# Two transposes of the convolution branch by DMA instead of TensorE, convolution taps issued earlier, last pass reordered

### Which function is being tuned?

```python
def layer(x, conv_hist, ...):
    h = rmsnorm(x, g_mix)
    z = h @ w_in + b_in                       # 1024 -> 4096: a_lin, a_gate, u, v, g_a, g_b
    g_a = jax.nn.sigmoid(z[..., o:o + D_MODEL])
    g_b = jax.nn.sigmoid(z[..., o + D_MODEL:o + 2 * D_MODEL])
    glu = a_lin * jax.nn.sigmoid(a_gate)      # 512 channels
    xc = jnp.concatenate([conv_hist.astype(glu.dtype), glu], axis=1)
    yc = depthwise_causal(xc, w_dw, b_dw)     # 31 taps
    y_a = jax.nn.silu(layernorm(yc, ln_a_g, ln_a_b)) @ w_a_out + b_a_out
    vn = layernorm(v, ln_v_g, ln_v_b)
    y_b = (u * spatial_gating(vn, w_s, b_s)) @ w_b_out
    x = x + (g_a * y_a + g_b * y_b) @ w_o
    h2 = rmsnorm(x, g_ffn)
    gu = h2 @ w_ffn_in                        # 1024 -> 2 x 2816
    x = x + (jax.nn.silu(gu[..., :D_FF]) * gu[..., D_FF:]) @ w_ffn_out
    return x, new_conv, vn
# y = rmsnorm(x, g_final)
```

### Which lines change?

From pass 1 on (`t > 0`) the convolved channels `ycsb` are brought to rows in `yctm` by four `dma_start_transpose` on ScalarE's queue, issued after ga tile 3 (`y_to_rows`); after ga tile 5 ScalarE takes the roots, normalises the four tiles in place in SBUF, and issues four more DMA transposes back to `sa` (`y_rows`); the Silu then works in SBUF. The statistics are taken from SBUF, ahead of the spatial gating's additions on VectorE. TensorE's `yt` and `sa` groups stay in pass 0 alone, two of them to a PSUM bank. The tap schedule in the FFN is moved ahead (16 taps a stage instead of 14, 100 and 116 instead of 90 and 108 in the output stages). The blocks fo01 and fo11 are kept in pass 0 instead of pass 2. In the last pass w_o's first two tiles go together by contraction block, fo1 goes tile by tile, each tile's final norm and store follow its addition, and the stores are halved and issued from SP.

```diff
--- before.py
+++ after.py
@@ -313,9 +319,11 @@
             order += [("gb", m, i) for i in range(4) for m in M]
             if t == 0:
                 order += [("xT", m, i) for m, i in tiles(1)]
-            order += [("yt", m, i) for m, i in T2]
+            if t == 0:
+                order += [("yt", m, i) for m, i in T2]
             order += [("gb", m, i) for i in range(4, 8) for m in M]
-            order += [("sa", m, i) for m in M for i in range(4)]
+            if t == 0:
+                order += [("sa", m, i) for m in M for i in range(4)]
             order += [("bo", m, c) for c in range(8) for m in M]
             order += [("ao", m, c) for c in range(8) for m in M]
             if more:
...
@@ -334,7 +342,14 @@
             if t == 0 and NIT > 2:
                 order += [("xT", m, i) for m, i in tiles(2)]
             order += [("fo1", m, i) for m, i in T2]
-        PLACE = {key: g for g, key in enumerate(order)}
+
+        PLACE, HOLD = {}, []
+        for key in order:
+            second = key[0] in ("yt", "sa") and key[2] % 2 == 1
+            if not second:
+                HOLD.append([])
+            HOLD[-1].append(key)
+            PLACE[key] = len(HOLD) - 1
         assert len(PLACE) == len(order)
         CNT = {}
         _seen = {}
...
@@ -353,8 +368,17 @@
             g = PLACE[stage, m, i]
             if g < 8:
                 return None
-            key = order[g - 8]
+            key = HOLD[g - 8][-1]
             return ev_[key[0]], CNT[key]
+
+        def half(stage, m, i):
+
+            return slice(512 * (i % 2), 512 * (i % 2) + 512)
+
+        def pair_ends(stage, m, i):
+
+            keys = HOLD[PLACE[stage, m, i]]
+            return len(keys) if keys[-1] == (stage, m, i) else 0
 
 
         HSEQ = [key for key in order if key[0] in ("xT", "hT2")]
...
@@ -394,7 +418,7 @@
 
             if name in ("fu0", "fu1", "fu2", "fu3", "fu4"):
                 return min(1, NIT - 1)
-            if name in ("fg1", "fg3", "fo01", "fo11"):
+            if name in ("fg1", "fg3"):
                 return min(2, NIT - 1)
             return -1 if name in ("a_gate", "a_lin", "v") else 0
 
...
@@ -566,16 +590,15 @@
 
             def conv_rows(t):
 
-                if t == 0:
-                    pe.wait_ge(ev_["conv"], cnt("conv", ITERS[0][-1], 3))
-                else:
-                    pe.wait_ge(s_cvp, TAPS * t)
+                pe.wait_ge(ev_["conv"], cnt("conv", ITERS[0][-1], 3))
                 for m, i in tiles(t):
                     b = take_bank("yt", m, i)
                     for cc in range(4):
-                        ins = pe.transpose(out=psb(b)[:, cc * 128:(cc + 1) * 128],
+                        a = half("yt", m, i).start + cc * 128
+                        ins = pe.transpose(out=psb(b)[:, a:a + 128],
                                            in_=ycsb[:, cc, tcol(m, i)], identity=ident_b[:])
-                    ins.then_inc(pe_["yt"], 1)
+                    if pair_ends("yt", m, i):
+                        ins.then_inc(pe_["yt"], pair_ends("yt", m, i))
 
             def v_groups(t):
 
...
@@ -674,18 +697,22 @@
                 if t == 0:
                     for m, i in tiles(1):
                         to_hT("xT", m, i)
-                conv_rows(t)
+                if t == 0:
+                    conv_rows(t)
                 gb_groups(t, 1)
 
-                pe.wait_ge(ev_["yt"], cnt("yt", *tiles(t)[-1]))
-                for m in M:
+                if t == 0:
+                    pe.wait_ge(ev_["yt"], cnt("yt", *tiles(t)[-1]))
+                for m in M if t == 0 else []:
                     for cc in range(4):
                         b = take_bank("sa", m, cc)
                         for i in range(nt(m)):
-                            ins = pe.transpose(out=psb(b)[:, i * 128:(i + 1) * 128],
+                            a = half("sa", m, cc).start + i * 128
+                            ins = pe.transpose(out=psb(b)[:, a:a + 128],
                                                in_=yctm[:, SLOTS[m][i], cc * 128:(cc + 1) * 128],
                                                identity=ident_b[:])
-                        ins.then_inc(pe_["sa"], 1)
+                        if pair_ends("sa", m, cc):
+                            ins.then_inc(pe_["sa"], pair_ends("sa", m, cc))
 
                 Wb = weights(t, "b_out")
                 pe.wait_ge(ev_["sgu"], cnt("sgu", *tiles(t)[-1]))
...
@@ -697,7 +724,10 @@
                                             rhs=ybin[:, kc, cols(m)], start=(kc == 0), stop=(kc == 3))
                         ins.then_inc(pe_["bo"], 1)
                 Wa = weights(t, "a_out")
-                pe.wait_ge(ev_["sa"], cnt("sa", M[-1], 3))
+                if t == 0:
+                    pe.wait_ge(ev_["sa"], cnt("sa", M[-1], 3))
+                else:
+                    pe.wait_ge(s_sil, 4 * t)
                 for c in range(8):
                     for m in M:
                         b = take_bank("ao", m, c)
...
@@ -710,8 +740,23 @@
                     gate_groups(t + 1, weights(t, "a_gate"))
                 W0 = weights(t, "wo0")
                 W1 = weights(t, "wo1")
-                pe.wait_ge(s_mg, 8 * (ORD[M[-1]] + 1))
-                for m, i in tiles(t):
+                if t + 1 < NIT:
+                    pe.wait_ge(s_mg, 8 * (ORD[M[-1]] + 1))
+                    together = []
+                else:
+
+                    together = tiles(t)[:2]
+                    banks = [take_bank("wo", m, 2 * i + h) for m, i in together for h in range(2)]
+                    for kc in range(8):
+                        pe.wait_ge(s_mg, 8 * ORD[M[-1]] + kc + 1)
+                        for a, (m, i) in enumerate(together):
+                            for h in range(2):
+                                ins = pe.matmul(psf(banks[2 * a + h]), lhsT=h_now[:, kc, tcol(m, i)],
+                                                rhs=(W1 if h else W0)[:, kc, :], start=(kc == 0),
+                                                stop=(kc == 7))
+                                if kc == 7:
+                                    ins.then_inc(pe_["wo"], 1)
+                for m, i in tiles(t)[len(together):]:
                     for h in range(2):
                         b = take_bank("wo", m, 2 * i + h)
                         W = W0 if h == 0 else W1
...
@@ -749,6 +794,16 @@
                     st = "fo%d" % h
                     for m, i in T2:
                         take_bank(st, m, i)
+                    if h == 1 and t == NIT - 1:
+
+                        Wq = [weights(t, "fo1%d" % q) for q in range(3)]
+                        for m, i in T2:
+                            for j in range(NJ):
+                                ins = pe.matmul(psf(bank(st, m, i)), lhsT=RR[:, j, tcol(m, i)],
+                                                rhs=Wq[j // 8][:, j % 8, :], start=(j == 0),
+                                                stop=(j == NJ - 1))
+                            ins.then_inc(pe_[st], 1)
+                        continue
                     for q in range(3):
                         W = weights(t, "fo%d%d" % (h, q))
                         nk = 8 if q < 2 else 6
...
@@ -835,9 +890,31 @@
             def yc_normal(m, i):
                 k = SLOTS[m][i]
                 act.wait_ge(s_lnb[1], tcnt(m, i))
-                act.activation(out=yctm[:, k, :], in_=psb(bank("yt", m, i))[:, 0:512],
+                act.activation(out=yctm[:, k, :], in_=psb(bank("yt", m, i))[:, half("yt", m, i)],
                                func=AF.Identity, scale=lr[:, 1, k:k + 1],
                                bias=lnb[:, 1, k:k + 1]).then_inc(ev_["yt"], 1)
+
+            def y_to_rows(t):
+
+                for cc in range(4):
+                    act.wait_ge(s_cvp, TAPS * (t - 1) + 4 * (KW - 1) + cc + 1)
+                    act.dma_start_transpose(out=yctm[:, 0:4, cc * 128:(cc + 1) * 128],
+                                            in_=ycsb[:, cc, 0:TP]).then_inc(d_yt, 16)
+
+            def y_rows(t):
+
+                T2 = tiles(t)
+                for m, i in T2:
+                    ln_root(1, m, i)
+                for m, i in T2:
+                    k = SLOTS[m][i]
+                    act.wait_ge(s_lnb[1], tcnt(m, i))
+                    act.activation(out=yctm[:, k, :], in_=yctm[:, k, :], func=AF.Identity,
+                                   scale=lr[:, 1, k:k + 1], bias=lnb[:, 1, k:k + 1]).then_inc(s_yc, 1)
+                for a, (m, i) in enumerate(T2):
+                    act.wait_ge(s_yc, 4 * (t - 1) + a + 1)
+                    act.dma_start_transpose(out=sa[:, 0:4, tcol(m, i)],
+                                            in_=yctm[:, SLOTS[m][i], :]).then_inc(d_sa, 16)
 
             def gate_sigmoids(t):
                 for i in range(4):
...
@@ -948,21 +1025,32 @@
                         for m in M:
                             c = hh * 4 + i
```

(91 more changed lines are left out.)

### Where does the old version spend its time?

One profiled execution on the slowest core, in us unless ns is written; L12 is line 12 of the kernel. 1 busy time (PEld: TensorE's weight loads), 2 busy tenths in 40 slices (PEclk: granted clock), 3 DMA queues, 4 the chain that ended last, 5 costly groups with the idle time before them and its releaser, 6 DMA issues.

```text
span 3447.3 us, 51661 instructions; the slowest of 8 cores (3422.8 to 3447.3 us)
## 1 busy us (share of the span) xinstructions
PE 3348.7 (97%) x16995; PEld 1577.1 (46%) x16995; DVE 2451.9 (71%) x4105; ACT 1181.2 (34%) x1928; POOL 128.2 (4%) x197
## 2 busy tenths in 40 slices
PE   7999999997999999999999999999999999999988
PEld 3555444443444444444444444444444444444433
DVE  4377677685887868778686877868687786868732
ACT  4431432414324242332415233241433324142321
POOL 1011010000000000000000000000000000000000
PEclk9999999999999999999999999999999999999999
DMA  9889699587474554646456474644647455454532
GB/s 213 172 172 191 226 194 228 165 174 217 148 235 149 165 212 157 226 151 211 169 164 221 144 233 155 190 185 164 220 145 239 148 183 195 161 186 162 197 115 112
DMA packets 192490, 628.49 MB, mean 182 GB/s; under 512 B 65933, under 2 KB 107973, under 8 KB 138599
## 3 DMA queue, kind: packets, MB, share of 16 engines
q1 hardware_dynamic: 66567, 465.68, 39.5%
q0 software_dynamic: 70000, 143.71, 17.4%
q10 hardware_dynamic: 55664, 15.80, 3.1%
HBM read 590.49 MB, written 64.53 MB: 190 GB/s over the span
## 4 chain that ended last, share of the span: by engine, by line
PE 89%; DMA 4%; ACT 3%; issue 2%; DVE 2%; POOL 0%; DVEq 0%; ACTq 0%; SPq 0%; POOLq 0%
PE ps L513 55%; PE ps L760 16%; PE ps L719 7%; PE ps L592 3%; PE ps L705 3%; PE ps L696 2%; DMA ring<-wscr 2%; PE ps L563 1%; DMA ring<-w_in 1%; PE ps L504 1%; ACT RR L808 1%; DVE st L1072 1%; ACT L964 1%; DMA ring<-w_ffn_in 1%; PE ps L668 0%
## 5 line engine op out<-in xcount | busy, mean ns | idle before, releaser
L513 PE MATMUL ps<-hT,ring 128*128 128x512 bf16 (+1 forms) x9792 | 2048.0, 371 | 31.7 <-DMA ring<-wscr 22.1
L513 PEld LDWEIGHTS ps<-hT,ring 128*128 128x128 bf16 x9792 | 935.4, 98 | 1121.2 <-issue 47.8
L1026 DVE SCALAR_TENSOR_TENSOR acc<-gl,wcol,acc 128x512 f32<-128x512 bf16 x1740 | 1188.0, 745 | 0.0
L760 PE MATMUL ps<-ring,RR 128*128 128x512 bf16 x2860 | 620.1, 379 | 0.1
L808 ACT ACTIVATE RR<-ps 128x512 bf16<-128x512 f32 x374 | 209.1, 580 | 818.5 <-PE ps L513 818.2
L760 PEld LDWEIGHTS ps<-ring,RR 128*128 128x128 bf16 x2860 | 279.7, 98 | 337.3 <-issue 0.3
L1278 DVE TENSOR_TENSOR RR<-ps,RR 128x512 bf16<-128x512 f32 x374 | 246.1, 663 | 234.4 <-PE ps L513 234.2
L788 ACT ACTIVATE junk<-xa 128x1024 bf16<-128x1024 f32 x135 | 142.6, 1057 | 770.0 <-DVE xa L1291 563.5
L808 ACT ACTIVATE RR<-ps,vcol 128x512 bf16<-128x512 f32 x340 | 216.1, 668 | 209.9 <-PE ps L513 209.4
L719 PE MATMUL ps<-ring,hT 128*128 128x512 bf16 x1040 | 228.8, 381 | 5.4 <-DVE hT L1240 5.4
L1224 DVE TENSOR_TENSOR hT<-ps,RR 128x512 bf16<-128x512 f32 (+1 forms) x136 | 90.1, 668 | 100.4 <-PE ps L696 100.3
(11 more groups left out here) (121 smaller groups left out, 1711.1 us busy)
## 6 DMA issues: line engine op xcount, KB each, us to landing
ring<-wscr SPq DMA_DIRECT2D x392, 1024.0 KB, 5.1
yp<-xa POOLq DMA_DIRECT2D x64, 512.0 KB, 6.8
xst<-xp POOLq DMA_DIRECT2D x15, 2048.0 KB, 20.4
xa<-xp POOLq DMA_DIRECT2D x15, 2048.0 KB, 12.8
wscr<-ring SPq DMA_DIRECT2D x27, 1024.0 KB, 8.7
ring<-wscr SPq DMA_DIRECT2D x30, 768.0 KB, 4.7
ring<-w_ffn_in POOLq DMA_DIRECT2D x40, 512.0 KB, 14.2
ring<-w_in POOLq DMA_DIRECT2D x16, 512.0 KB, 31.2
```

The lines of the kernel that those rows point to most:

```text
L513: ins = pe.matmul(psf(b, width(m)), lhsT=W[:, kc, w0:w0 + 128], rhs=h[:, kc, cols(m)], start=(kc == 0), stop=(kc == 7))
L760: ins = pe.matmul(psf(b), lhsT=RR[:, j, tcol(m, i)], rhs=W[:, kk, :], start=(j == 0), stop=(j == NJ - 1))
L1026: dve.scalar_tensor_tensor(out=ycsb[:, cc, 0:TP] if k == KW - 1 else a, in0=src, scalar=w, in1=a, op0=ALU.mult, op1=ALU.add).then_inc(s_cv ...
```

### What were the times without the change?

| | |
|---|---|
| median of 3 runs | 3461.07 us (3448.45 to 3465.57) |
| profiled execution | 3448.9 us, span of its slowest core 3447.3 us |
| TensorE matmuls | 3348.7 us busy, 97% |
| VectorE | 2451.9 us, 71% |
| ScalarE | 1181.2 us, 34% |
| DMA queues | q1 39.5%, q0 17.4%, q10 3.1% of 16 engines |
| chain that ended last | PE 89%, DMA 4%, ACT 3%, issue 2%, DVE 2% |
| TensorE waits for ring blocks read from the scratch tensor | 22.1 us in 2 waits |
| TensorE waits before the b_out matmuls | 17.5 us in 31 waits |
| statistics of one 128x512 tile | 0.70 us, and 0.18 us to aggregate |
| ScalarE table load | 1.28 us |
| normalising one 128x512 tile from PSUM | 0.78 us |

### Faster or slower?

The kernel now needs 10.3% more time.

The changed kernel takes 3816 us against 3458 us (medians): 1.103 times as long, 95% interval 1.099 to 1.108. The profiled execution has a span of 3811.9 us on its slowest core. Ratios are against the kernel before, run beside the other on the same chip.

The account below looks back on a forecast made before the run. It took TensorE, busy 97% of the span, to bound the kernel. Its terms summed as 3461 + 135 - 18 = 3578 us; it forecast 3570 us, 8 times in 10 between 3480 and 3640.

Parts of the forecast that it names:

- the path: ScalarE waits for the transposes before evicting ga tile 6, eight banks ahead of gb tile 2, so TensorE stands still there.
- the transposes leave TensorE: From pass 1 on, two blocks of 16 transposes and the short waits around them go: 3.1 us a pass, 47 in all.
- the landing: First four DMA transposes, issued after ga tile 3: landed 7.5 to 9.5 us on, reckoned from a landing of 5.5 us.
- the 8.5 to 13 that the prediction reckoned with: TensorE's standstill a pass at gb tile 2: ScalarE's chain takes 18.8 to 23.4 us, TensorE gets there after 10.3 us.
- an issue costs ScalarE a fixed 0.65 to 1.3 us: DMA transpose issues on ScalarE: 1.3 us for one of twice the size, 2.6 to 5.2 us for the second four.
- 2 us a pass for the clock: Matmuls after a TensorE wait run slower: 64 took 15.7 us instead of 13.8 after a 4.9 us wait.
- the 18 us that the last pass and the blocks kept in pass 0 were to give back: About 10 us from the w_o wait and the end of the last pass, 8 us from TensorE's waits for the ring.
- its terms give 9.6 us a pass and not 9: Net loss a pass from TensorE's standstill and clock, less the transposes saved: stated as +9 us, +135 us in 15 passes.

### Why the prediction had the path right and under a third of the loss

The main cause of the outcome: each pass, the four DMA transposes that bring the convolved channels to rows are in flight while GpSimd loads 4 MB of input frames (2 MB each for xa and xst), so in 11 of the 15 passes they land 23 to 36 us after the first issue. ScalarE waits for them in order, with ga tiles 6 and 7 and gb tiles 0 and 1 not evicted, and TensorE stands still for 27 us a pass, 405 us in all. With the loads held back until both sets of transposes had landed TensorE waited 14.9 us a pass and the ratio to the kernel before fell from 1.103 to about 1.050: the collision is 12 of the 27 us, and the rest is the wait for even an undelayed set at that place in ScalarE's order, which the prediction had nearly right. With ScalarE's norm and second transposes moved six tiles later as well, the ratio fell to 1.0075. With the transposes given back to TensorE, and the rest of the change kept, it was 0.989.

Point by point:

- Right: that the transposes leave TensorE and that this is worth little. The prediction put it at 3.1 us a pass: two blocks of 1.06 and 1.05 us and the waits around them. By the waits before the b_out matmuls over all passes (17.5 us in all, 1.2 a pass) it is 3.3.
- Right: the path. It said that ScalarE's wait for the transposes holds back ga tile 6, eight PSUM banks ahead of gb tile 2, and that TensorE stops there. The trace shows just this, and one stop more: in a middle pass TensorE waits 9.0 us at gb tile 0, since the first four issues alone held ga tile 4 back, and 23.5 us at gb tile 2.
- Wrong, and the step that failed: the landing. The prediction took 7.5 to 9.5 us from the first issue to the last landing, from the 5.5 us median of the DMA transposes that the kernel had already. Those run elsewhere in the pass; in the 9 us around one of their sets the queues carried them (54% of the DMA engines' time) and the ring (41%), and no load or store of GpSimd. Here it measured 23 to 36 us in 11 of 15 passes. In the last pass, which has no xst load and in which the xa load went out 7.4 us after the first issue, it was 10.7 us, and TensorE waited 12.4 us. With the loads out of the way in every pass the set took 9 to 16 us and TensorE waited 14.9 us a pass, not far from the 8.5 to 13 that the prediction reckoned with: the rest of the sum was of the right size.
- Wrong in the same step: that an issue costs ScalarE a fixed 0.65 to 1.3 us. Alone it takes 1.2 us, though the transfer has half the bytes of the earlier ones; beside the loads one took up to 10.4 us, and in the middle pass four held ScalarE 15.7 us.
- Too small: 2 us a pass for the clock. It measured 5.3 us in the middle pass, since there were two waits and each was followed by matmuls at 1.2 GHz (48 matmuls in 13.37 us; at 2.4 GHz 32 take 6.9, so 48 take 10.4). Over all passes 27.0 us of waiting and 3.3 us saved would make 23.7 us; 27 us were lost (402 us in 15 passes), so about 3 us are left for the clock.
- Too small: the 18 us that the last pass and the blocks kept in pass 0 were to give back. It is 1.1%, 38 us: 22 us of waits for ring blocks, 5 us before w_o, and 8 us at the end, where 8.3 instead of 16.2 us pass after the last addition. These parts were read from the traces and not run one by one.
- Small slips in the sum: its terms give 9.6 us a pass and not 9, and the forecast of 3570 us is 8 us under the sum of 3578. Neither counts beside the 246 us that the forecast was short.

The sign was in the kernel before. Its own DMA transposes had a median landing of 5.5 us but a longest one of 32.9, and a longest issue of 10.0 us. Both stand in one of the two of its 13 sets that were issued together with GpSimd's two 512 KB loads of a block of w_ffn_out. That set, and what TensorE waited for right behind it:

```profile
746.97 1.50 POOL L1331 DMA_DIRECT2D ring<-w_ffn_out  x2 [19.73 <-issue]
747.00 21.11 ACTq L887 DMA_TRANSPOSE hT<-htm  x4
...
793.71 1.87 PE L513 MATMUL ps<-hT,ring 128*128 128x512 bf16 x4 [16.71 <-DMA ring<-wscr]
```

A set with no such load beside it, the queues in the 9 us around it:

```profile
q10 hardware_dynamic: 3168, 0.79, 54.0%
q1 hardware_dynamic: 176, 1.25, 41.1%
```

In the first of these sets four issues held ScalarE 21.1 us, and the last transfer landed 44 us after the first issue; in the other set with such a load it was 16.6 and 35 us, and in the 11 sets without, 7 to 8 and 12 to 17 us. The waits behind the two sets, 16.7 and 5.4 us, are the 22 us for the ring. In the changed kernel, which keeps these blocks in pass 0, none of these transposes takes over 2.7 us to issue or 10.8 us to land, and both waits are gone.

The Trainium skill ("VectorE: DVE Perf Modes", section "The three transpose paths") has 390 ns for a 128x128 bf16 transpose on TensorE and 1309 ns by DMA. By that alone the choice looks small. The traces agree with the order and not with the weight: TensorE's 16 transposes occupied it 1.06 us here, 66 ns each, while the four DMA transfers that do the same work cost 1.2 us each to issue on ScalarE, and 2.5 us each to land with nothing beside them.

Left open: which part of the 9 to 16 us that the first set still takes with the loads held is the ring's traffic and which the output stores on GpSimd's queue. Both were in flight, and neither was taken away alone; nor was one of the two 2 MB loads held without the other. It wasn't tried either why load packets too were slow in the middle of the collision (72 packets in 12 us, with 0.56 MB moved by all queues together).

### What carries over to other kernels?

A DMA's landing time read in one stage isn't its time in another: before moving work to DMA, look at what is in flight at that point of the timeline, above all bulk loads that start on the same event, and read the longest landing of a group and where it stands, not only the median. When an in-order engine that frees PSUM banks has to wait for a transfer, what counts is the number of banks ahead (here 10 us of TensorE's work from ga tile 3), so put the wait where the evictions behind it are not yet due. A bulk load can be held back until the small transfers are in, all of them: held for one set alone it met the next.

### What did the runs show of the hardware?

- Issuing a DMA transpose of 128x512 bf16 occupies ScalarE for 1.2 us (1.20 to 1.25, in the kernel whose second set had nothing beside it), about as long as one of 128x1024 (median 1.31), and up to 10.4 us while other queues' bulk loads run.
- One such transpose is 544 packets of about 240 bytes. The trace records 0.019 us for each with the DMA engines otherwise idle and 0.21 us, waiting included, beside 4 MB of loads.
- The second set was quick in the changed kernel (median 2.5 us a transfer): in the pass shown no ring or load packet moved beside it. With the loads held for the first set alone the median was 8.7 us, and with the norm later too 14.2 us. With the loads held for both sets and the norm later TensorE ran on, about 1 MB of ring traffic moved beside the set, and the median was 5.2 us.
